# Low parts of the split weights: from GpSimd to VectorE, in a decoder layer on eight cores

### What does this kernel compute?

```python
h = rms_norm(x, norm_mix)
p = h @ w_in                                   # q, k, v of attention, rw, two gates
q, k_att, v_att, rw, gate_a, gate_b = split_last(p, IN_SPLITS)
rw = token_shift_mix(rw, tshift_mix)           # p + (prev - p) * mu
r, k, v, dw, da, dg = split_last(rw, (1024, 1024, 1024, 64, 64, 160))
y_attn = sliding_window_attention(q, k_att, v_att, attn_sinks)
y_rwkv = rwkv7_time_mix(r, k, v, dw, da, dg, ...)   # a recurrence over all tokens before
x = x + (sigmoid(gate_a) * (y_attn @ w_branch_attn)
         + sigmoid(gate_b) * (y_rwkv @ w_branch_rwkv)) @ w_out
h = rms_norm(x, norm_ffn)
x = x + (silu(h @ ffn_gate) * (h @ ffn_up)) @ ffn_down
out = rms_norm(x, norm_final)
```

### Which lines change?

The subtraction that makes a low part is the same operation on the same tiles. All 34 are now in VectorE's program: the thirty that GpSimd made stand behind the same filling steps as their high parts do in ScalarE's program, and VectorE waits at each for `hi_ready`. GpSimd has no program, and one semaphore, `lo_dve`, counts all low parts for TensorE and for the loads.

```diff
         def wait_low(engine, i):
 
-            if i < FIRST_PARTS:
-                engine.wait_ge(lo_dve, i + 1)
-            else:
-                engine.wait_ge(lo_pool, i - FIRST_PARTS + 1)
+            engine.wait_ge(lo_dve, i + 1)
...
-        @block.gpsimd
-        def _(pool):
-
-            for i in range(FIRST_PARTS, len(SPLIT_SLOTS)):
-                part = i % PART_RING
-                pool.wait_ge(hi_ready, i + 1)
-                G.tensor_tensor(wlo[part][:], raw[RAW_AT[SPLIT_SLOTS[i]]][:], whi[part][:].bitcast(f32), SUB
-                                ).then_inc(lo_pool, 1)
...
                 if s.tile_end and s.tile in SHAPED_AT:
                     shape(s.tile)
+                for i in SPLIT_AFTER.get(s.slot, []) if s.slot_end else []:
+                    low_part(i)
```

More of the change, by code:

```diff
@@ L336, in build_layer @@
     MUL, ADD, SUB, MAX = ALU.mult, ALU.add, ALU.subtract, ALU.max
-    V, A, PE, G = nc.vector, nc.scalar, nc.tensor, nc.gpsimd
+    V, A, PE = nc.vector, nc.scalar, nc.tensor
     keep = Arena(nc, -(-nc.sbuf_base // 64) * 64)
@@ L471, in build_layer @@
         raw_loaded = [sem(f"raw_loaded{s}") for s in range(RINGS[-1])]
-        hi_ready, lo_pool, lo_dve, slot_done = sem("hi_ready"), sem("lo_pool"), sem("lo_dve"), sem("slot_done")
+        hi_ready, lo_dve, slot_done = sem("hi_ready"), sem("lo_dve"), sem("slot_done")
         bank_read, shaped = sem("bank_read"), sem("shaped")
```

### What did one profiled run look like?

How to read it: one execution, slowest core, us unless ns; L and a number is a source line. 1 busy time by engine, 2 the same in 40 slices (tenths; PEclk the granted TensorE clock), 3 DMA queues, 4 the chain that set the end, 5 groups by cost and what they waited for, 6 DMA issues and landing times.

```text
span 1050.5 us, 17911 instructions; the slowest of 8 cores (1036.3 to 1050.5 us)
## 1 busy us (share of the span) xinstructions
PE 887.6 (84%) x7602; PEld 470.2 (45%) x7602; DVE 410.9 (39%) x780; ACT 261.2 (25%) x498; POOL 72.6 (7%) x34
## 2 busy tenths in 40 slices
PE   4999988999999999999788899877676776676666
PEld 3865756767566666666464543211121111111112
DVE  6730577877666656577667322000000000000002
ACT  6512423243433434341542411000000000000011
POOL 0002111111112011110000000000000000000000
PEclk9999999999999999999989999999999999999999
DMA  9777581255445554732999899999999999999994
GB/s 270 233 248 226 156 248 41 61 149 142 141 149 143 167 173 132 207 109 84 324 315 342 239 337 317 343 317 324 333 320 339 321 335 323 322 337 323 336 325 172
DMA packets 72384, 255.34 MB, mean 243 GB/s; under 512 B 8304, under 2 KB 9584, under 8 KB 72304
## 3 DMA queue, kind: packets, MB, share of 16 engines
q1 hardware_dynamic: 72304, 254.19, 76.3%
HBM read 253.63 MB, written 0.52 MB: 242 GB/s over the span
## 4 chain that ended last, share of the span: by engine, by line
PE 47%; DMA 38%; DVE 8%; ACT 2%; DVEq 1%; issue 1%; POOL 1%; SPq 1%
DMA raw<-w_slots 37%; PE bank L1337 12%; PE bank L1352 6%; PE bank L1354 5%; PE bank L1353 4%; PE bank L1347 3%; DMA X<-xT 1%; PE bank L1685 1%; PE bank L1657 1%; PE bank L1372 1%; POOL wlo L660 1%; PE bank L1533 1%; DVEq L914 1%; PE bank L1647 1%; PE bank L1520 1%
## 5 line engine op out<-in xcount | busy, mean ns | idle before, releaser
L1337 PE MATMUL bank<-raw,H 128*64 128x512 f32 x704 | 189.6, 636 | 69.3 <-DMA raw<-w_slots 67.3
L1352 PE MATMUL bank<-H,whi 128*128 128x512 f32 x272 | 117.9, 433 | 19.6 <-DVE wlo L920 13.4
L1337 PEld LDWEIGHTS bank<-raw,H 128*64 128x64 f32 x704 | 39.9, 138 | 206.7 <-DMA raw<-w_slots 162.1
L1330 PE MATMUL bank<-raw,G 128*64 128x512 f32 x352 | 94.5, 616 | 38.8 <-DMA raw<-w_slots 38.5
L667 ACT ACTIVATE token_major<-bank 128x512 f32<-128x512 f32 x38 | 22.7, 597 | 365.1 <-PE bank L1337 365.1
L1354 PE MATMUL bank<-H,wlo 128*128 128x512 f32 x272 | 108.8, 400 | 0.0
L1353 PE MATMUL bank<-H,whi 128*128 128x512 f32 x272 | 108.8, 400 | 0.0
L660 POOL TENSOR_TENSOR wlo<-raw,whi 128x1024 fp32r<-128x1024 f32 x30 | 72.4, 2413 | 395.0 <-ACT whi L667 395.0
L996 DVE TENSOR_TENSOR gate_n<-bank,rstd 128x256 f32<-128x256 f32 x11 | 4.7, 424 | 230.8 <-PE bank L1372 230.7
L1337 PE MATMUL bank<-raw,H_own 128*64 128x512 f32 x320 | 78.3, 605 | 0.0
L1352 PEld LDWEIGHTS bank<-H,whi 128*128 128x128 f32 x272 | 52.3, 192 | 50.9 <-issue 32.6
(11 more groups left out here) (246 smaller groups left out, 1129.5 us busy)
## 6 DMA issues: line engine op xcount, KB each, us to landing
raw<-w_slots SPq DMA_DIRECT2D x470, 512.0 KB, 18.6
X<-xT SPq DMA_DIRECT2D x8, 512.0 KB, 11.1
ups<-w_ups SPq DMA_DIRECT2D x8, 192.0 KB, 7.9
cst<-consts SPq DMA_DIRECT2D x1, 512.0 KB, 13.4
resid<-x_own SPq DMA_DIRECT2D x1, 512.0 KB, 17.3
out<-M SPq DMA_DIRECT2D x2, 256.0 KB, 2.1
mask_stage<-mask_f SPq DMA_DIRECT2D x1, 224.0 KB, 4.9
att_const<-att_cst SPq DMA_DIRECT2D x1, 104.0 KB, 5.3
```

What stands on the lines that cost most here:

```text
L1330: return PE.matmul(down_acc[c][heads[e], :], G2[t.index % 2][:, k, :], columns, start=t.index == 0 and k < 2, stop=t.index == NF - 1 and k ...
L1337: return PE.matmul(dense[BANK[s.tile]][heads[k_at % 2], :], tokens, columns, start=k_at < 2, stop=k_at >= t.slots * WM_K - 2)
L1352: PE.matmul(bank[:], hi, H[:, s.k, 0, :], start=s.tile_start, stop=False)
```

### How long did it take before?

| what | value |
|---|---|
| median of 3 runs | 1046.82 us (lowest 1046.16 us) |
| the profiled execution | 1052.23 us, its span on the slowest core 1050.5 us |
| TensorE busy | 887.6 us (84% of the span) |
| VectorE, ScalarE, GpSimd busy | 410.9, 261.2, 72.6 us |
| weights and inputs read | 253.63 MB, 242 GB/s over the span |
| TensorE idle ahead of the first of the three split products (line 1352) | 19.6 us, of which 13.4 us until VectorE's low parts (line 920) |
| a 128x512 subtraction into `kbuf` on VectorE (line 951), 8 of them | 0.69 us at the median, 2.65 us the longest |

### Faster or slower?

Run time stayed within half a per cent, up by 0.22%.

The kernel after the change takes 1047.33 us at the median of 20 runs, the kernel before 1045.15 us at the median of 20. The ratio is 1.0022, with a 95% interval from 1.0014 to 1.0030: the change costs about 2.3 us. The profiled execution of the kernel after took 1048.02 us; that of the kernel before took 1052.23 us, 7 us over its own median. The two profiles are therefore compared stretch by stretch in the first 620 us and not by their spans: there the change of the time between two matmuls is alike on the eight cores at most places, though the cores of one execution run up to 9 us apart by then.

A forecast was written before the change was run, and what follows sets the result against it. TensorE was taken to set the pace where the change acts, the weight stream from about 500 us; 1046.8 - 4 - 1.5 + 3 gave about 1044 us, predicted as 1044.5 us, range 1039 to 1050 us.

The forecast's parts named there:

- TensorE bounds the recurrence and VectorE has room there: Between 340 and 400 us TensorE is busy 59.65 of 60 us, VectorE 38.50, so added VectorE work is mostly hidden.
- The 37 us of new VectorE work: Thirty low parts at 1.225 us each on VectorE, most of it between 64 and 465 us.
- A loss or gain of the first half moves the end by as much: From about 500 us the weight stream bounds the kernel, so first-half changes move the end by the same amount.
- GpSimd stalls VectorE, worth 1 to 2 us: VectorE operations between SBUF tiles stall while GpSimd writes a low part; removing this gives 1 to 2 us where TensorE waits.
- The gains, put at 5.5 us: 4 us from low parts that come sooner and 1.5 us from removed VectorE stalls.
- a low part that comes 1.2 us sooner takes away perhaps 4 us of TensorE's waits: Of TensorE's 19.5 us of low-part waits, 6 us belong to GpSimd's parts; perhaps 4 us of these go.
- The cost, put at 2 to 3 us: Between 80 and 160 us, VectorE waiting in order for ScalarE's high parts holds up shaping and pair 0's preparation, 2 to 3 us.

### Why the prediction missed the direction

**The main cause.** The forecast was a gain of 2.3 us (1044.5 us), and the change costs 2.3 us (1047.33 us against 1045.15 us, ratio 1.0022). It costs time because four of the thirty low parts stand in VectorE's in-order program just where TensorE is about to wait for VectorE: at 70, 143, 148 and 160 us. With only these four put back on GpSimd the kernel ran at 0.9924 of the kernel before; with only these four on VectorE and the other twenty-six on GpSimd it ran at 1.0053. With all thirty on VectorE but three of the four moved within its order (ahead of the key's preparation, behind the masked copies into `Ln`, behind the block inverse) it ran at 0.9977. The other twenty-six low parts are therefore a gain taken together, and the four cost near 1% (1.0022 less 0.9924, two ratios from different occasions).

**TensorE bounds the recurrence and VectorE has room there: right where nothing urgent stands behind a low part.** From 340 to 400 us TensorE is busy 60.00 of 60 us after the change, with 42.64 us of VectorE work instead of 38.50 us. The 37 us of new VectorE work cost TensorE about 5 us, all at single places.

**A loss or gain of the first half moves the end by as much: right in direction.** Net 2.1 us between 64 and 620 us by the matmul starts, 2.3 us at the end. With the four back on GpSimd the stretches sum to -4.4 us and the end moved by 0.76%, 7.9 us; these 3.5 us more are not explained. With only the four on VectorE the stretches sum to 7.6 us and the end moved by 0.53%, 5.6 us; with three moved, -0.5 us and 2.4 us faster. So the single stretches fit the end to 2 or 3 us only, which is as much as the change itself costs.

**GpSimd stalls VectorE, worth 1 to 2 us: right.** The removed stall near 252 us was worth 0.7 to 0.8 us to TensorE on every core. At the start of pair 0 another one paid for a low part. There, before, a subtraction of 128x64 between SBUF tiles took 2.31 us while GpSimd wrote a low part, and 0.23 us after. By the Trainium skill ("SBUF — State Buffer", in the section on who interferes with whom), a VectorE instruction with two SBUF inputs contends with a GpSimd instruction that reads SBUF, since its second input comes through the shared read interface. By that rule the trace agrees: the subtraction ended at 150.77 us, 0.09 us behind GpSimd's operation.

**The gains, put at 5.5 us, were mis-sized.** The step "a low part that comes 1.2 us sooner takes away perhaps 4 us of TensorE's waits" failed: as the mean of the eight cores the waits behind the first four low parts fell by 0.7 us, from 5.6 to 4.9 us. One of them, near 70 us, grew from 2.2 to 3.2 us on every core, and one of 0.6 us near 225 us is new; the others fell by 2.3 us. A low part on VectorE takes 1.2 us less, but it starts only when VectorE comes to it: near 70 us it began at 70.2 us, though the high part was ready at 67.9 us, behind the sums and 0.49 and 0.69 us of key preparation. All stretches with a gain sum to 2.8 us. Among the gains are 0.4 us in each of three pairs from the wait for GpSimd's low part, and 0.8 us at 255 us where the stalled subtraction had been.

**The cost, put at 2 to 3 us, was 4.9 us, and its form was missed.** The prediction named a wait for ScalarE's high part as what holds VectorE up. The longest such wait at the four places, 1.85 us at 160 us, held up the serial block inverse by 0.33 us only, as the matmul that the inverse reads ended no sooner; the 1.22 us of work behind it then became 1.2 us of TensorE idle. At the other three the high part was there at once or (at 143 us) within 0.5 us. It is the 1.2 us of work itself that stood in front of something urgent. The stretches with a loss: +1.5 us at 64 to 72 us, +2.3 us at 145 to 157 us, +1.2 us at 157 to 164 us. The prediction looked between 80 and 160 us; the first was not in the sum at all.

**The granted clock was left out.** TensorE's wait for `Ln`, the tile that the masked copies near 151 us fill at the start of pair 0, grew by 1.7 us as the mean of the eight cores (from 1.7 to 2.9 us on core 0), and the mean granted clock from 150 to 157 us is 0.755 over the eight cores, 0.915 before; that is 1.1 us of the 2.3 us lost at 145 to 157 us. Before, three cores of eight had a stretch of half clock there, after, seven. The three cores whose half clock did not grow lost 0.4, 1.2 and 0.4 us between the same matmuls, the other five, whose waits grew more, too, 2.5 to 4.3 us. Near 71 us half clock was granted on three cores before and on six after. From 145 to 190 us it was granted for 4.3 us a core before, 7.2 us after, 10.2 us with the four alone on VectorE, and 2.1 us with the four on GpSimd. That the idle time brings the low clock about is read from this and was not tested by itself. One kernel speaks against a simple link: with three low parts moved, the wait for `Ln` was 1.5 to 2.2 us and half clock was still 8.5 us a core.

So the sum had gains twice too large and a cost 2 us too small, with nothing in it for the place at 70 us and for the granted clock: -2.8 + 4.9 us instead of -5.5 + 3 us. The central value assumed an average place for thirty equal operations, while the cost sat in four.

### What carries over to other kernels?

When work moves from a free-running engine into another engine's in-order program, its price is not its duration times its count: look at each place, and ask whether the other engines wait for what stands right behind it. Put it behind the urgent step, or ahead of work that nobody waits for; three such moves turned a ratio of 1.0022 into 0.9977 here, with the same work on the same engines. A mixed assignment, with the few awkward ones left on the slow but idle engine, gave 0.9924. When the trace of one core shows a wait that grew, look at the other cores too: the wait for `Ln` grew by 1.2 us on core 0 and by 3.0 us on core 4.

### What had not been expected of the hardware

A short extra wait of TensorE can come with a loss longer than itself. At the start of pair 0, where the wait for `Ln` was 0.2 to 1.7 us before, three cores of eight were granted half the clock for 3.4 us each; where it was 2.7 to 3.3 us after, seven were, for 3.4 to 6.8 us, and the one left out had the shortest wait. On some cores the half clock began during the wait and on others behind it. The same half-clock stretches also came with a wait of 1.7 us on single cores, so the wait alone does not decide.

Not every VectorE operation is stalled while GpSimd writes a low part. In the kernel before, GpSimd's operation ran on core 2 from 327.11 us on for 2.41 us, and masked copies out of PSUM beside it took as long as ahead of it (timeline):

```profile
326.57 0.28 DVE L1222 COPY_PREDICATED lq_own<-masks,bank 128x128 f32<-128x128 uint8 x1
...
327.11 2.41 POOL L660 TENSOR_TENSOR wlo<-raw,whi 128x1024 fp32r<-128x1024 f32 x1 [11.27 <-ACT whi L667]
...
327.24 0.28 DVE L1222 COPY_PREDICATED lq_own<-masks,bank 128x128 f32<-128x128 uint8 x1
```
